# A mixture-of-experts loop: one iteration fewer, and the last block as straight code behind it

**Trace summary.** One profiled execution on the slowest core, in us unless ns is written; L12 is line 12 of the kernel. 1 busy time (PEld: TensorE's weight loads), 2 busy tenths in 40 slices (PEclk: granted clock), 3 DMA queues, 4 the chain that ended last, 5 costly groups with the idle time before them and its releaser, 6 DMA issues.

```text
span 2563.4 us, 32159 instructions
## 1 busy us (share of the span) xinstructions
PE 2413.9 (94%) x12058; PEld 1946.4 (76%) x12058; DVE 1755.0 (68%) x1806; ACT 1385.1 (54%) x1455; POOL 46.1 (2%) x87
## 2 busy tenths in 40 slices
PE   6989999998999997877988999999999999999997
PEld 3757778875787884756886788888888888888886
DVE  3569753426333334778655989898889888888886
ACT  3366343333222222565545677777777777777775
POOL 0001000001000000000000000000000000000000
PEclk8989999999999998988998999999999999999998
DMA  7245223345434333313462889999999999989894
GB/s 269 76 131 186 66 91 105 109 157 190 139 107 140 99 100 114 99 42 103 148 236 99 335 351 368 351 366 350 367 342 369 356 361 352 364 343 373 339 373 178
DMA packets 104679, 579.36 MB, mean 226 GB/s; under 512 B 11920, under 2 KB 13840, under 8 KB 54800
## 3 DMA queue, kind: packets, MB, share of 16 engines
q1 hardware_dynamic: 93072, 536.21, 56.8%
q0 software_dynamic: 11520, 41.95, 4.7%
HBM read 577.06 MB, written 1.05 MB: 226 GB/s over the span
## 4 chain that ended last, share of the span: by engine, by line
PE 85%; DVE 9%; ACT 3%; issue 1%; DMA 1%; SPq 0%; DVEq 0%; ACTq 0%
PE bank L616 25%; PE bank L618 25%; PE bank L617 25%; DVE cacc L1534 2%; PE bank L679 2%; PE bank L986 1%; PE bank L778 1%; DVE rstd L1475 1%; PE bank L1051 1%; PE bank L798 1%; DVE t L1490 1%; PE bank L654 1%; DVE al L1496 1%; DVE wlo L1455 1%; DMA mod_s<-in_mod 1%
## 5 line engine op out<-in xcount | busy, mean ns | idle before, releaser
L1756 DVE TENSOR_TENSOR elo<-eraw,ehi 128x2048 fp32r<-128x2048 f32 x388 | 884.9, 2287 | 136.3 <-ACT ehi L1143 135.1
L1143 ACT CAST ehi<-eraw 128x2048 fp32r<-128x2048 f32 x388 | 741.3, 1914 | 253.7 <-PE bank L618 249.8
L1455 DVE TENSOR_TENSOR wlo<-raw,whi 128x1024 fp32r<-128x1024 f32 x220 | 269.5, 1225 | 309.8 <-ACT whi L1099 308.0
L616 PE MATMUL bank<-ah,whi 128*128 128x512 f32 (+1 forms) x1088 | 399.9, 368 | 23.9 <-DVE al L1496 15.6
L616 PE MATMUL bank<-ehi,xgh 128*128 128x512 f32 x1024 | 405.8, 396 | 1.5 <-DVE xgl L1762 1.2
L617 PE MATMUL bank<-elo,xgh 128*128 128x512 f32 x1024 | 399.6, 390 | 0.0
L618 PE MATMUL bank<-ehi,xgl 128*128 128x512 f32 x1024 | 399.4, 390 | 0.0
L617 PE MATMUL bank<-al,whi 128*128 128x512 f32 (+1 forms) x1088 | 391.1, 359 | 0.0
L618 PE MATMUL bank<-ah,wlo 128*128 128x512 f32 (+1 forms) x1088 | 390.9, 359 | 0.0
L1099 ACT CAST whi<-raw 128x1024 fp32r<-128x1024 f32 x220 | 229.2, 1042 | 129.4 <-PE bank L618 117.3
L616 PEld LDWEIGHTS bank<-ah,whi 128*128 128x128 f32 x1088 | 208.3, 191 | 70.3 <-DVE al L1496 17.5
(11 more groups left out here) (270 smaller groups left out, 2778.7 us busy)
## 6 DMA issues: line engine op xcount, KB each, us to landing
eraw<-in_moe SPq DMA_DIRECT2D x388, 1024.0 KB, 4.9
raw<-in_dense SPq DMA_DIRECT2D x220, 512.0 KB, 3.5
mod_b<-in_mod POOLq DMA_DIRECT2D x48, 512.0 KB, 5.3
mod_a<-in_mod POOLq DMA_DIRECT2D x32, 512.0 KB, 4.2
mod_s<-in_mod SPq DMA_DIRECT2D x16, 512.0 KB, 12.9
hres<-in_xT SPq DMA_DIRECT2D x1, 2048.0 KB, 8.1
wsT<-in_wsT SPq DMA_DIRECT2D x2, 512.0 KB, 3.6
out_h<-hres SPq DMA_DIRECT2D x2, 512.0 KB, 3.0
```

The source lines that it names most:

```text
L616: pe.matmul(dst, wh, xh, start=first, stop=False, skip_group_check=True)
L1143: nc.scalar.copy(ehi[c % ESPLIT][:], eraw[c % ERAW][:]).then_inc(e_hi, 1)
L1455: dve.tensor_tensor(wlo[c % SPLIT][:], raw[c % RAW][:], whi[c % SPLIT][:].bitcast(F32), ALU.subtract).then_inc(w_lo, 1)
L1756: dve.tensor_tensor(elo[c % ESPLIT][:], eraw[c % ERAW][:], ehi[c % ESPLIT][:].bitcast(F32), ALU.subtract).then_inc(e_lo, 1)
```

**Old kernel.**

- median of three runs: 2568.89 us (2568.54 to 2573.36)
- the profiled execution's own time: 2565.24 us
- its span in the trace: 2563.4 us
- mean granted TensorE clock: 0.968
- busy share of the span: TensorE, its weight loads, VectorE, ScalarE: 94%, 76%, 68%, 54%
- chain that ended last: TensorE, VectorE, ScalarE, issue, DMA: 85%, 9%, 3%, 1%, 1%
- weight chunks of the experts fetched: 388 of 1 MB

**Reference program.**

```python
def moe_swiglu(h, w_router, w13, w2):
    ...
    padded = (counts + MOE_BLOCK - 1) // MOE_BLOCK * MOE_BLOCK
    ...
    def expert_block(args):
        xb, e = args
        a, g = jnp.split(xb @ w13[e], 2, axis=-1)
        return (jax.nn.silu(a) * g) @ w2[e]
    out = lax.map(expert_block, (rows.reshape(n_blocks, MOE_BLOCK, d), block_expert))
    y = out.reshape(n_rows, d)[dest] * w_s[:, None]
    return jnp.zeros_like(h).at[token_s].add(y)
```

**Modification.** The loop runs over `n_last`, one less than the number of blocks, which VectorE writes into a second column of `niter_i`. The last block is written out behind the loop with the steps of `LAST_STEPS`: no gather, no `a` and `g` products for a next block, and neither fetches nor splits of chunks of a next block. ScalarE's copy of `y` gets a wait of its own on the `w2` product's count. The arithmetic on the blocks that exist is the same.

```diff
--- before.py
+++ after.py
@@ -94,10 +94,15 @@
 
 ECHUNKS = [(*_s, _p) for _s in STEPS for _p in range(parts_of(_s[0]))]
 
+
+LAST_STEPS = [_s for _s in STEPS if _s[0] != "gather" and not (_s[0] in ("a", "g") and _s[1] == NB)]
+LAST_CHUNKS = [(*_s, _p) for _s in LAST_STEPS for _p in range(parts_of(_s[0]))]
+
 EPRE = 4
 EFIRST = ECHUNKS.index(("a", NB, 0, 0))
 ECH = KD // 2 * HN
 EN = 6 * NB
+EN_LAST = len(LAST_CHUNKS)
 ERAW = 6
 ESPLIT = 6
 
@@ -318,7 +323,7 @@
         wtp = place("wtp", [P, 2, BLOCKS + 1], F32)
         ids_f = place("ids_f", [P, BLOCKS], F32)
         ids_i = place("ids_i", [P, BLOCKS], I32)
-        niter_i = place("niter_i", [P, 1], I32)
+        niter_i = place("niter_i", [P, 2], I32)
         assert at[0] <= ah_at, (at[0], ah_at)
         U = rc[:, 0:128]
         tri = rc[:, 128:400].rearrange("p (b c) -> p b c", b=17)
@@ -565,8 +570,8 @@
                 fetch_first(i)
 
             sp.wait_ge(niter_ready, 1)
-            n_iter = sp.value_load(niter_i[0:1, 0:1], min_val=BLOCKS_MIN, max_val=BLOCKS_MAX)
-            with sp.Fori(0, n_iter) as it:
+            n_last = sp.value_load(niter_i[0:1, 1:2], min_val=BLOCKS_MIN - 1, max_val=BLOCKS_MAX - 1)
+            with sp.Fori(0, n_last) as it:
                 this = sp.value_load(ids_i[0:1, bass.ds(it, 1)], min_val=0, max_val=EXPERTS - 1)
                 following = sp.value_load(ids_i[0:1, bass.ds(it + 1, 1)], min_val=0, max_val=EXPERTS - 1)
                 for c in range(EN):
@@ -575,8 +580,12 @@
                     m = c + ERAW
                     of_next = m >= EN or ECHUNKS[m][1] == NB and ECHUNKS[m][0] != "w2"
                     fetch(A["moe"][bass.ds(following if of_next else this, 1)], stored(m), EPRE + m)
-
-            sp.wait_ge(e_lo, n_iter * EN + (EPRE + ERAW))
+            this = sp.value_load(ids_i[0:1, bass.ds(n_last, 1)], min_val=0, max_val=EXPERTS - 1)
+            for m in range(ERAW, EN_LAST):
+                sp.wait_ge(e_lo, n_last * EN + (EPRE + m - ERAW + 1))
+                fetch(A["moe"][bass.ds(this, 1)], stored(ECHUNKS.index(LAST_CHUNKS[m])), EPRE + m)
+
+            sp.wait_ge(e_lo, n_last * EN + (EPRE + EN_LAST))
             for half in range(2):
                 sp.wait_ge(fin_ready, KD // 2 * (half + 1))
                 ks = slice(KD // 2 * half, KD // 2 * (half + 1))
@@ -1018,6 +1027,7 @@
             product13(1, 0, 2, None)
             pe.wait_ge(niter_ready, 1)
             n_iter = pe.value_load(niter_i[0:1, 0:1], min_val=BLOCKS_MIN, max_val=BLOCKS_MAX)
+            n_last = pe.value_load(niter_i[0:1, 1:2], min_val=BLOCKS_MIN - 1, max_val=BLOCKS_MAX - 1)
 
             def scatter(it, last):
 
@@ -1032,9 +1042,9 @@
                     pe.matmul(b[:], STr[:, t, :], yl[:, cols], start=False, stop=True,
                               skip_group_check=True).then_inc(sct_psum, 1)
 
-            with pe.Fori(0, n_iter) as it:
+            def iteration(it, steps):
                 c = EPRE
-                for kind, q, half in STEPS:
+                for kind, q, half in steps:
                     if kind == "scatter":
                         scatter(it, half)
                         if half:
@@ -1069,6 +1079,9 @@
                             pe.wait_ge(xg_lo, it * 2 + 4)
                         product13(("a", "g").index(kind), it, c, it * NB + q)
                     c += parts_of(kind)
+            with pe.Fori(0, n_last) as it:
+                iteration(it, STEPS)
+            iteration(n_last, LAST_STEPS)
             scatter(n_iter, 0)
             scatter(n_iter, 1)
 
@@ -1407,30 +1420,40 @@
                 round_e(0, c)
             act.wait_ge(niter_ready, 1)
             n_iter = act.value_load(niter_i[0:1, 0:1], min_val=BLOCKS_MIN, max_val=BLOCKS_MAX)
-            with act.Fori(0, n_iter) as it:
+            n_last = act.value_load(niter_i[0:1, 1:2], min_val=BLOCKS_MIN - 1, max_val=BLOCKS_MAX - 1)
+            def round_next(it, c, steps):
+                if steps is STEPS or c < EPRE + EN_LAST:
+                    round_e(it, c)
+
+            def iteration(it, steps):
                 c = EPRE
-                for kind, q, half in STEPS:
+                for kind, q, half in steps:
                     if (kind, half) == ("scatter", 1):
                         copy_slots(it + 2)
                     elif kind == "turn":
                         act.wait_ge(hT_psum, it * NB + (q + 1))
                         nc.scalar.copy(hTh[:], ps[4][:].rearrange("p (k s) -> p k s", k=KQ)).then_inc(hT_hi, 1)
                     elif kind == "w2":
-                        round_e(it, c + ESPLIT)
+                        round_next(it, c + ESPLIT, steps)
                         if q == NB - 1:
 
+                            act.wait_ge(e_used, it * EN + (c + 1))
                             act.wait_ge(sct_psum, it * 4 + 4)
                             nc.scalar.copy(yh[:, half * 512:half * 512 + 512], (STAT, MISC)[half][:]
                                            ).then_inc(y_hi, 1)
                     elif kind in ("a", "g"):
-                        round_e(it, c + ESPLIT)
+                        round_next(it, c + ESPLIT, steps)
                         if kind == "a":
                             silu(it, c, it * NB + q)
-                        if (kind, q) == ("g", NB - 1):
+                        if (kind, q) == ("g", NB - 1) and steps is STEPS:
                             act.wait_ge(e_used, it * EN + (c + 2))
                             copy_gathered(it * 2 + 2)
-                        round_e(it, c + ESPLIT + 1)
+                        round_next(it, c + ESPLIT + 1, steps)
                     c += parts_of(kind)
+
+            with act.Fori(0, n_last) as it:
+                iteration(it, STEPS)
+            iteration(n_last, LAST_STEPS)
 
             for t in range(2):
                 act.wait_ge(sct_done, n_iter * 4 + 4)
@@ -1817,7 +1840,8 @@
             chain(dve.tensor_tensor(prod[:, 0], choose[:], per_block(eid16), ALU.mult))
             chain(dve.tensor_reduce(ids_f[:], prod[:, 0], AX.X, ALU.add))
             chain(dve.tensor_copy(ids_i[:], ids_f[:]))
-            dve.tensor_copy(niter_i[:], before[:, 16:17]).then_inc(niter_ready, 1)
+            chain(dve.tensor_copy(niter_i[:, 0:1], before[:, 16:17]))
+            dve.tensor_scalar(niter_i[:, 1:2], before[:, 16:17], 1.0, None, ALU.subtract).then_inc(niter_ready, 1)
             dve.wait_ge(niter_ready, 1)
 
             def of_blocks(dst, src16):
@@ -1835,6 +1859,7 @@
             rest_e(0, 4)
             rest_e(0, 5)
             n_iter = dve.value_load(niter_i[0:1, 0:1], min_val=BLOCKS_MIN, max_val=BLOCKS_MAX)
+            n_last = dve.value_load(niter_i[0:1, 1:2], min_val=BLOCKS_MIN - 1, max_val=BLOCKS_MAX - 1)
 
             dve.wait_ge(e_exp, 2)
             chain(dve.tensor_scalar(ew[:, 4:6], ew[:, 2:4], 1.0, None, ALU.add))
@@ -1861,12 +1886,16 @@
                     dve.scalar_tensor_tensor(macc[:, t, cols], ps[5 + m % 3][:], wtp[:, t, bass.ds(it, 1)],
                                              macc[:, t, cols], ALU.mult, ALU.add).then_inc(sct_done, 1)
 
-            with dve.Fori(0, n_iter) as it:
+            def rest_next(it, c, steps):
+                if steps is STEPS or c < EPRE + EN_LAST:
+                    rest_e(it, c)
+
+            def iteration(it, steps):
                 c = EPRE
-                for kind, q, half in STEPS:
+                for kind, q, half in steps:
                     if kind == "scatter":
                         add_rows(it, half)
-                        if half:
+                        if half and steps is STEPS:
 
                             dve.wait_ge(st_ready, it + 2)
                             slots_of(rrp, bass.ds(it + 1, 1))
@@ -1875,20 +1904,24 @@
                         dve.tensor_tensor(hTl[:], ps[4][:].rearrange("p (k s) -> p k s", s=P),
                                           hTh[:].bitcast(F32), ALU.subtract).then_inc(hT_lo, 1)
                     elif kind == "w2":
-                        rest_e(it, c + ESPLIT)
+                        rest_next(it, c + ESPLIT, steps)
                         if q == NB - 1:
                             dve.wait_ge(y_hi, it * 2 + (half + 1))
                             cols = slice(half * 512, half * 512 + 512)
                             dve.tensor_tensor(yl[:, cols], (STAT, MISC)[half][:], yh[:, cols].bitcast(F32),
                                               ALU.subtract).then_inc(y_lo, 1)
                     elif kind in ("a", "g"):
-                        rest_e(it, c + ESPLIT)
+                        rest_next(it, c + ESPLIT, steps)
                         if kind == "g":
                             hidden(it, c, q)
-                        if (kind, q) == ("g", NB - 1):
+                        if (kind, q) == ("g", NB - 1) and steps is STEPS:
                             rest_gathered(it * 2 + 2)
-                        rest_e(it, c + ESPLIT + 1)
```

(5 more changed lines are left out.)

**After the run.** Change in run time: -0.7%.

The kernel after takes 2550.51 us (median of 6 runs, 2548.0 to 2553.48), the kernel before 2568.59 us (6 runs, 2565.36 to 2573.36). The ratio is 0.993, with a 95% interval from 0.9917 to 0.9942: 18.1 us less by the medians. The profiled execution took 2548.0 us, its span is 2546.1 us, 17.3 us under the span before.

The account below looks back on a forecast made before the run. The prediction took TensorE to bound the expert loop; 14.5 + 3.5 + 0.8 - 1.8 - 0.5 = 16.5 us would come off, from 2568.9 to 2552.4 us, range 2547 to 2559.

Parts of the forecast that it names:

- The spare work: Last block, TensorE: gather for a block that does not exist, 3.57 us, and products `a` and `g`, 5.47 us each, removed: 14.5 us.
- The new wait behind the last transposition: Last `turn`, now directly followed by the product needing its result: 1.8 us of new waiting for copy and subtraction.
- The scatter's wait: Behind the last matmul, before the second `yl`: without splits the 5.2 us wait falls to about 1.7 us, 3.5 us won.
- The clock in the scatter: Last scatter: the shorter wait keeps the clock, 0.50 before; VectorE's four additions then set the pace, gaining 0.8 us.
- The loop's entry: At the loop's entry: the second count and its loads cost 0.5 us.
- The stall on leaving the loop: Written-out block: bringing in new code for three engines could add about 26 us on TensorE's path, near 2578 us; slower 0.04.

**Why the prediction was right.**

The main cause is work that TensorE no longer does. In the loop it was busy all the time (1069 us of the 1069 from 1431 to 2500 us, before and after), and it lost a gather of 3.57 us and two products of 5.44 and 5.59 us, all of them for a block that does not exist. With this work alone put back, on chunks already split, the kernel took 2562.5 us, against 2550.5 us without it and 2568.6 us before the change: 12.0 of the 18.1 us. The ten chunks that are no longer fetched and split won nothing in the stream itself: with TensorE's work put back, the way from the loop's first scatter to the last was 3.6 us shorter than before the change (1108.4 against 1112.0 us), which is all of it the wait ahead of that last scatter, where a split had stood in ScalarE's and in VectorE's queue.

- **The spare work, forecast 14.5 us.** The traces have 3.57 us for the gather, 5.44 for the `a` product and 5.59 for the `g` product, 14.6 us together. The prediction misread one row on the way: the 5.47 us that it took for the spare `a` product are the block's own `a` product behind the gather. The spare one, a little later, has the same 24 matmuls and took 5.44 us, so the sum did not suffer.
- **The new wait behind the last transposition, forecast 1.8 us.** From the transposition's start to that of the next product it is now 2.08 us, 1.7 us more than before; the profile shows 1.5 us of it as TensorE's wait for one copy of 0.58 us and one subtraction of 0.69 us with their hand-overs. With the spare work put back the wait is gone, as forecast.
- **The scatter's wait, forecast to fall from 5.2 to about 1.7 us.** By the profile TensorE's idle time there was 5.0 us, not 5.2, and it fell to 1.4. With six chunks fetched and split again, and nothing else, it was 5.0 us again, with a subtraction of 2.28 us between the two `yl`. The prediction named only VectorE's subtraction, and that is half of the 3.6 us: ScalarE's rounding of 1.90 us stood in the way as well. The second `yh` began 2.23 us behind the start of the last matmul before, 0.43 us after; from it to the start of the second `yl` it took 2.44 us before, 0.62 after.
- **The clock in the scatter, forecast 0.8 us.** The granted clock is 1.00 there (2.4 GHz), not 0.50 (1.2 GHz), and the stretch up to the last addition is 0.98 us shorter. The additions do set the pace now: TensorE waits 0.4 us for one of them.
- **The loop's entry, forecast 0.5 us.** The second count costs 0.18 us on VectorE's path. This term had no row behind it and was sized too high.
- **The stall on leaving the loop, feared as the other side.** The prediction put it at about 26 us, for code that is new to three engines; the block written out is new code to four, SyncE included. With the last block written out whole, spare work included, the kernel took 2569.5 us, a ratio of 1.0007 (0.9999 to 1.0016), so by the interval straight code costs at most 4.1 us and gains at most 0.3. The Trainium skill, in "Runtime: NRT & Kernel Launch", section "Instruction fetch mechanics", says that the sequencer streams straight code by itself and that crossing a block of it is mostly hidden; this run fits that. TensorE was also busy without a gap through the turns of the loop (the 1069 us above), and the loop gave nothing back when one turn of it was replaced by straight code. The same section of the Trainium skill warns that a taken branch breaks the prefetch and stalls when its target is outside the window that is already fetched; no such stall shows on TensorE here.

The sum forecast was 16.5 us; the spans differ by 17.3. The same terms from the traces are 14.6 + 3.6 + 1.0 - 1.7 - 0.2 = 17.3 us. The entry cost 0.3 us less than forecast and the clock gave 0.2 us more; each of the others came within 0.1 us. That the medians differ by 18.1 us is within the spread of single runs, which is 5.5 us after (2548.0 to 2553.5).

**What to carry to other kernels.**

A skewed loop that does the next round's first work in this round does that work once too often. Where the bounding engine does it, its rows in the last round are the gain, nearly one for one; where another engine does it, only that part counts which stands in its queue ahead of a result that the bounding engine waits for. Take the covered waits off again: the spare work hid a hand-over of 1.5 us, and removing it brought that into the open. For the same reason the two parts do not simply add: with the spare work gone, six chunks fetched and split cost 9.0 us (9.8 in the traces), while with it in place all ten cost 6.1 us (4.6 in the traces).

**What the runs showed of the hardware.**

A wait of TensorE can cost more than its own length. In the kernel after, waits of 1.48 us (behind the last transposition) and 1.44 us (ahead of the scatter) left the granted clock at 1.00 (2.4 GHz). With six chunks fetched and split again behind the last real ones, the wait for `hTl`, the low part of the transposed block, was 4.6 us, the clock fell to 0.50 (1.2 GHz) in it and was still there for the first nine matmuls behind it, and the 24 matmuls behind it took 7.78 us instead of 5.68. So that wait cost 3.1 us by its length and 2.1 us by the clock.
